# Out-projection in 24 parts, the norms' logarithms under its first part, attention behind them, score transposes four steps late, PSUM banks by age, and a reordered start

## What was changed

The out-phase is cut in 24 parts (8, 7 and 7 matmuls of each chunk) where it was cut in 16. The norms of tiles n+1 and n+2, which stood in the last slots of the in-phase, stand at the head of the out-phase: `nm`, `ln` and `xp` in part 0, `ap` in parts 3 to 6; key, query and value products begin at part 6 and the scores of unit u at part 6+u. Transposes and their copies stand four parts behind their scores. The pooling windows are put one chunk at a time. PSUM banks for a phase are ordered by when they were last taken; transposes and `pv` get one bank each, and scores a ring of four. In the first two tiles the scaled input of the pooling goes to eight buffers where it went to two, the sums of squares are added by TensorE one by one between other work, and the order of all engines is new.

```diff
@@ -108,19 +111,17 @@
             puts(p, "act", at + c, ("sq", m, 0, c))
             puts(p, "pool", at + c + 1, ("ss", m, 0, c))
     elif m < N:
-        puts(p, "pe", NM_AT, ("nm", m, 0), ("nm", n + 1, 1))
-        puts(p, "act", LN_AT, ("ln", m, 0), ("ln", n + 1, 1), ("xp", m, 0), ("xp", n + 1, 1))
         for c in range(8):
-            puts(p, "act", 9 + c, ("sq", m, 0, c))
-            puts(p, "pool", 9 + c, ("ss", m, 0, c))
-            puts(p, "dve", 17 + c // 2, ("ap", m, 0, c))
+            puts(p, "act", 15 + c // 2, ("sq", m, 0, c))
+            puts(p, "pool", 15 + c // 2, ("ss", m, 0, c))
     return p
 
 
...
+U_AT = 6
+K_AT = 6
+AP_P = 3
+OUT = 24
 
 
 def plan_out(n, N, NT):
...
+            puts(p, "pool", 15 + c // 2, ("ss", 3, 0, c))
         return p
-    if not NT <= m < N and n + 1 < N and n > 0:
-        puts(p, "pe", 0, ("nm", n + 1, 1))
-        puts(p, "act", 0, ("ln", n + 1, 1), ("xp", n + 1, 1))
+    norms = []
+    if m < N:
+        norms.append((m, 0))
+    if n + 1 < N and n > 0:
+        norms.append((n + 1, 1))
     if m < NT:
-        puts(p, "pe", 0, ("nm", m, 0))
-        puts(p, "act", 0, ("ln", m, 0), ("xp", m, 0))
-        for i, (a, b) in enumerate(PAIRS):
-            puts(p, "dve", 3 * i + 1, *windows(m, a, b))
-            puts(p, "pool", max(3 * i - 1, 0), ("x1", m, a), ("x1", m, b))
+        norms.reverse()
+    puts(p, "pe", 0, *(("nm",) + x for x in norms))
+    puts(p, "act", 0, *(("ln",) + x for x in norms), *(("xp",) + x for x in norms))
...
+            c = 7 - i
+            puts(p, "dve", 6 + 3 * i // 2 if n else 3 + 3 * i // 2, *window(m, c))
+            puts(p, "pool", 3 + 3 * i // 2 if n else 3 * i // 2, ("x1", m, c))
...
+        puts(p, "pe", K_AT, ("k", m, 0), ("q", m, 0), ("q", m, 1), ("v", m, 0), ("v", m, 1))
+        puts(p, "act", K_AT, ("ek", m, 0), ("eq", m, 0), ("eq", m, 1))
+        puts(p, "dve", K_AT, ("ev", m, 0), ("ev", m, 1))
...
-            puts(p, "act", c - 2, ("eq", m, c))
+            puts(p, "pe", c - 2 + K_AT, ("q", m, c))
+            puts(p, "act", c - 2 + K_AT, ("eq", m, c))
         for u in range(16):
             s = U_AT + u
             if u % 2 == 0 and u >= 2:
-                puts(p, "pe", s + 3, ("pv", m, u // 2 - 1))
+                puts(p, "pe", s + 4, ("pv", m, u // 2 - 1))
             puts(p, "pe", s, ("s", m, u))
-            puts(p, "dve", s + 1, ("rc", m, u))
             puts(p, "dve", s, ("b", m, u))
+            if u:
+                puts(p, "dve", s, ("rc", m, u - 1))
             puts(p, "act", s, ("x", m, u))
             puts(p, "pool", s + 1, ("nr", m, u))
-            puts(p, "pe", s + 3, ("t", m, u))
-            puts(p, "dve", s + 3, ("tc", m, u))
+            puts(p, "pe", s + 4, ("t", m, u))
+            puts(p, "dve", s + 4, ("tc", m, u))
             if u % 2 == 0 and u >= 2:
-                puts(p, "act", s + 3, ("eo", m, u // 2 - 1))
-        puts(p, "pe", U_AT + 19, ("pv", m, 7))
-        puts(p, "act", U_AT + 19, ("eo", m, 7))
+                puts(p, "act", s + 4, ("eo", m, u // 2 - 1))
+        puts(p, "dve", U_AT + 16, ("rc", m, 15))
+        puts(p, "pe", U_AT + 20, ("pv", m, 7))
+        puts(p, "act", U_AT + 20, ("eo", m, 7))
     if n + 1 < N and n > 1:
         for c in range(8):
-            puts(p, "dve", 11 + c // 2, ("ap", n + 1, 1, c))
+            puts(p, "dve", (4 if m < NT or m >= N else AP_P + 2) + c // 4, ("ap", n + 1, 1, c))
     if n >= NT:
         for d in range(7):
-            puts(p, "act", 2 * d + 2, ("sq", n, 2, d))
-            puts(p, "pool", 2 * d + 3, ("ss", n, 2, d))
...
+            puts(p, "act", 3 * d + 3, ("sq", n, 2, d))
+            puts(p, "pool", 3 * d + 4, ("ss", n, 2, d))
+        puts(p, "act", OUT, ("sq", n, 2, 7))
+        puts(p, "pool", OUT, ("ss", n, 2, 7))
     return p
 
...
-            puts(p, "pool", i - 1, ("x1", 1, a), ("x1", 1, b))
-        if i:
...
-    puts(p, "pe", 6, ("nm", 1, 1))
-    puts(p, "act", 6, ("ln", 1, 1), ("xp", 1, 1))
+            puts(p, "dve", i - 1, *windows(1, a, b))
+        at = (1, 3, 5, 6)[i]
+        puts(p, "pe", at, ("pm", 1, a), ("pm", 1, b))
+        puts(p, "act", at, ("pe", 1, a), ("pe", 1, b))
+        puts(p, "dve", at + 1, ("hp", 1, a), ("hp", 1, b))
+        puts(p, "act", at + 1, ("sq", 1, 1, a), ("sq", 1, 1, b))
+        puts(p, "pool", at + 1, ("ss", 1, 1, a), ("ss", 1, 1, b))
+    puts(p, "pe", 7, ("nm", 1, 1))
+    puts(p, "act", 7, ("ln", 1, 1), ("xp", 1, 1))
     for c in range(8):
-        puts(p, "dve", 6 + c // 4, ("ap", 1, 1, c))
+        puts(p, "dve", 7, ("ap", 1, 1, c))
...
     return p
...
-    out["pe"] += [("banks", "start"), ("nm", 0, 0), ("nm", 1, 0)]
...
-        out["pe"] += [("pm", 0, a), ("pm", 0, b)]
...
+    out["pe"] += [("banks", "start"), *adds(0, 0, *range(8)), ("pm", 0, c7), ("pm", 0, c6), *adds(1, 0, 0, 1, 2, 3),
+                  ("pm", 0, c5), ("pm", 0, c4), *adds(0, 1, c7, c6), *adds(1, 0, 4, 5, 6, 7),
+                  ("pm", 0, c3), ("pm", 0, c2), *adds(0, 1, c5, c4), ("pm", 0, c1), ("pm", 0, c0), *adds(0, 1, c3, c2, c1, c0)]
...
+    out["dve"] += [*windows(0, c7, c6), *windows(0, c5, c4), ("hp", 0, c7), ("hp", 0, c6), *windows(0, c3, c2),
+                   ("hp", 0, c5), ("hp", 0, c4), *windows(0, c1, c0), ("hp", 0, c3), ("hp", 0, c2), ("hp", 0, c1), ("hp", 0, c0),
+                   *windows(1, c7, c6), *(("ap", 0, 1, c) for c in range(8))]
+    out["pool"] += [("x1", n, c) for n in (0, 1) for c in range(7, -1, -1)]
...
-            pe, act, dve, pool = ([*late[e].get(16 + s, []), *plan[e].get(s, [])] for e in ("pe", "act", "dve", "pool"))
-            out["pe"] += [("in", t, jj)] + pe
+            pe, act, dve, pool = ([*late[e].get(OUT + s, []), *plan[e].get(s, [])] for e in ("pe", "act", "dve", "pool"))
+            out["pe"] += [("in", t, jj), *(x for x in pe if x[0] == "nm"), *(x for x in pe if x[0] != "nm")]
...
-            out["act"] += [("ig", t, jj)] + act
+            hold = s == 1 and len(ins) == 22 and t > NT
+            first = [x for x in act if x[0] in ("ln", "xp") and s < 4]
+            act = [x for x in act if x not in first]
+            if not hold and not first:
+                gate("act")
+            out["act"].append(("ig", t, jj))
+            if first:
+                out["act"] += first
+                gate("act")
+            out["act"] += act
...
+            if not hold:
+                gate("pool")
+                pend.clear()
+            pend.append((t, jj))
...
-        for s in range(16):
-            d = s // 2
-            out["pe"] += plan["pe"].get(s, []) + [("out", n, d, s % 2)]
+        for s in range(OUT):
+            d = s // 3
+            out["pe"] += plan["pe"].get(s, []) + [("out", n, d, s % 3)]
...
-            if s and s % 2 == 0:
+            if s and s % 3 == 0:
                 out["dve"].append(("fo", n, d - 1))
...
-    mixer_banks = {"start": (2, 3, 4, 5, 6, 7), "in": (6, 7), "out": (2, 3, 4, 5, 6, 7)}
-    fk = mk = 0
+    age = [0] * 8
...
+
+    def oldest(banks):
+        return sorted(range(0, banks, 2), key=lambda b: max(age[b], age[b + 1]))
 
     def take(b, key):
...
-    for s in steps["pe"]:
+        age[b] = now
+    for now, s in enumerate(steps["pe"], 1):
         if s[0] == "banks":
-            m_ring = mixer_banks[s[1]]
-            fk = mk = 0
+            order = oldest(6) if s[1] == "in" else [0, 2, 4, 6] if s[1] == "start" else [*oldest(6), 6]
+            if s[1] == "in":
+                f_ring = [b + ag for b in order for ag in range(2)]
+                m_ring = s_ring = [6, 7]
+            else:
+                f_ring = [order[0], order[0] + 1]
+                s_ring = [b + ag for b in order[1:-1] for ag in range(2)]
+                m_ring = [6, 7, *s_ring] if s[1] == "out" else s_ring + [6, 7]
+            fk = mk = sk = 0
         keys = []
         if s[0] == "in":
             for ag in range(2):
-                take(2 * (fk % 3) + ag, s + (ag,))
+                take(f_ring[2 * (fk % 3) + ag], s + (ag,))
...
             fk += 1
         elif s[0] == "out" and s[3] == 0:
-            take(fk % 2, s[:3])
+            take(f_ring[fk % 2], s[:3])
             fk += 1
+        elif s[0] in ("t", "pv"):
+            take(6 if s[0] == "t" else 7, s)
         elif s[0] == "s":
-            keys = [s + (0,), s + (1,)]
-        elif s[0] in ("k", "q", "v", "t", "pv", "o", "nm", "pm"):
+            for tb in range(2):
+                take(s_ring[sk % len(s_ring)], s + (tb,))
+                sk += 1
+        elif s[0] in ("k", "q", "v", "o", "nm", "pm"):
             keys = [s]
-        if s[0] == "nm" and s[1:] in ((0, 0), (1, 0), (0, 1)):
-            take(s[1], s)
-            keys = []
+        if s[0] == "na" and s[3] == pe_sums[s[1:3]][0]:
+            take(s[1], ("nm",) + s[1:3])
         for key in keys:
             take(m_ring[mk % len(m_ring)], key)
             mk += 1
...
+        wide = R[:, 0:8448].bitcast(F32).rearrange("p (c t) -> p c t", c=8)
...
 
```

(82 more changed lines are left out.)

94 lines of the change are left out of this document (31 added, 63 removed).

## The computation

```python
D_MODEL, BATCH, SEQ, D_FF = 1024, 8, 4096, 2816
def reference(x, ...):
    h = x
    for i in range(2):
        hn = rms_norm(h, norm_mix[i])
        if i == 0:                       # causal means over 2/4/8/16 tokens, minus hn, times a 256x256 matrix per group
            mix = pool_mixer(hn, pool_w, pool_b, pool_scale)
        else:                            # 16 heads of 64, 4 kv heads, window 128, blocks of 128, sinks, ALiBi
            mix = swa_sink_attention(hn, attn_w_qkv, attn_b_qkv, attn_sinks, attn_w_o)
        h = h + mix
        hn = rms_norm(h, norm_ffn[i])
        u = hn @ ffn_w_in[i]             # 1024 -> 2 x 2816, then a causal depthwise convolution of width 3
        a, g = split(conv3(u))
        h = h + (a * silu(g)) @ ffn_w_out[i]
    return rms_norm(h, norm_f)
```

## Where the time went without the edit

| what | before |
|---|---|
| median of 3 runs | 2603.68 us (2602.29 to 2606.78) |
| the profiled execution | 2600.64 us |
| its span, slowest core | 2599.6 us (cores 2588.8 to 2599.6) |
| TensorE matmul busy | 2380.1 us (92%), 11833 matmuls |
| VectorE busy | 1804.1 us (69%) |
| ScalarE busy | 1415.9 us (54%) |
| GpSimd busy | 1226.4 us (47%) |
| granted TensorE clock, mean of a core | 0.967 to 0.973 |
| chain of waits, by engine | PE 52%, DVE 25%, issue 12%, ACT 5%, DMA 3%, POOL 2% |

### One profiled run, no edit

How to read it: one execution, slowest core, us unless ns; L and a number is a source line. 1 busy time by engine, 2 the same in 40 slices (tenths; PEclk the granted TensorE clock), 3 DMA queues, 4 the chain that set the end, 5 groups by cost and what they waited for, 6 DMA issues and landing times.

```text
span 2599.6 us, 44978 instructions; the slowest of 8 cores (2588.8 to 2599.6 us)
## 1 busy us (share of the span) xinstructions
PE 2380.1 (92%) x11833; PEld 1067.1 (41%) x11833; DVE 1804.1 (69%) x3457; ACT 1415.9 (54%) x2753; POOL 1226.4 (47%) x1904
## 2 busy tenths in 40 slices
PE   3599988999999999999999998998999999999997
PEld 0244433444444444444444443444444444444443
DVE  4688458686867786767758768768767677677583
ACT  3456236273727365556656655665665565565352
POOL 3445447363636363444535535544544554454332
PEclk8899999999999999999999999999999999999999
DMA  9165795696969755555433534434445344335452
GB/s 241 43 146 116 181 280 152 194 215 194 209 202 207 207 163 163 181 151 156 170 114 130 195 108 144 174 127 155 150 137 185 109 143 178 121 115 173 145 178 88
DMA packets 66168, 418.74 MB, mean 161 GB/s; under 512 B 7296, under 2 KB 7424, under 8 KB 33408
## 3 DMA queue, kind: packets, MB, share of 16 engines
q1 hardware_dynamic: 59584, 376.01, 43.8%
q0 software_dynamic: 6336, 39.85, 9.8%
HBM read 404.82 MB, written 73.40 MB: 184 GB/s over the span
## 4 chain that ended last, share of the span: by engine, by line
PE 52%; DVE 25%; issue 12%; ACT 5%; DMA 3%; POOL 2%; DVEq 1%; SPq 0%; ACTq 0%; POOLq 0%
PE ps L689 20%; PE ps L701 16%; DVE acc L973 10%; DVE acc L977 9%; PE ps L739 5%; PE ps L802 4%; DVE region L1067 2%; DMA wbf<-wslot 2%; DVE hn L1037 2%; PE ps L747 2%; PE ps L777 1%; ACT acc L830 1%; PE ps L763 1%; ACT region L903 1%; POOL region L1172 1%
## 5 line engine op out<-in xcount | busy, mean ns | idle before, releaser
L689 PE MATMUL ps<-hn,wslot 128*128 128x512 bf16 x5632 | 1270.7, 382 | 38.7 <-DVE h L983 18.5
L689 PEld LDWEIGHTS ps<-hn,wslot 128*128 128x128 bf16 x5632 | 549.4, 98 | 726.1 <-issue 92.2
L830 ACT ACTIVATE acc<-ps,par_s 128x512 f32<-128x512 f32 x704 | 538.0, 773 | 441.4 <-PE ps L689 431.3
L973 DVE SCALAR_TENSOR_TENSOR acc<-ps,par_s,acc 128x512 f32<-128x512 f32 (+1 forms) x704 | 527.1, 749 | 235.1 <-ACT acc L830 196.0
L701 PE MATMUL ps<-act,wslot 128*128 128x512 bf16 x2640 | 607.7, 386 | 26.0 <-DVE h L983 20.6
L977 DVE SCALAR_TENSOR_TENSOR acc<-ps,par_s,acc 128x512 f32<-128x512 f32 (+1 forms) x704 | 526.5, 748 | 45.9 <-POOL region L1172 1.3
L1127 POOL TENSOR_TENSOR act<-acc 128x512 bf16<-128x512 f32 x330 | 368.9, 1118 | 263.5 <-ACT acc L838 259.7
L1158 POOL TENSOR_TENSOR region<-region,rec 128x1024 bf16<-128x1024 bf16 x128 | 242.3, 1893 | 335.7 <-DVE rec L1078 335.7
L701 PEld LDWEIGHTS ps<-act,wslot 128*128 128x128 bf16 x2640 | 251.2, 99 | 346.7 <-issue 74.1
L903 ACT ACTIVATE region<-region,negm 128x257 bf16<-128x257 f32 x512 | 254.7, 501 | 174.1 <-DVE negm L1067 174.0
L838 ACT ACTIVATE acc<-acc 128x512 f32<-128x512 f32 x352 | 221.4, 629 | 231.8 <-DVE acc L977 222.4
(11 more groups left out here) (64 smaller groups left out, 1512.3 us busy)
## 6 DMA issues: line engine op xcount, KB each, us to landing
wslot<-wbf SPq DMA_DIRECT2D x186, 1024.0 KB, 6.0
wslot<-wbf SPq DMA_DIRECT2D x120, 704.0 KB, 4.2
mid<-h SPq DMA_DIRECT2D x32, 512.0 KB, 7.1
h<-mid SPq DMA_DIRECT2D x8, 2048.0 KB, 11.6
out<-h SPq DMA_DIRECT2D x16, 1024.0 KB, 4.2
wbf<-wall POOLq DMA_DIRECT2D x15, 1024.0 KB, 16.6
h<-x SPq DMA_DIRECT2D x7, 2048.0 KB, 18.9
wslot<-wall POOLq DMA_DIRECT2D x11, 1024.0 KB, 17.0
```

Source lines behind the costliest of these rows:

```text
L689: m = pe.matmul(bank(s + (ag,)), w[:, kc * 512 + sub * 128:kc * 512 + sub * 128 + 128], hn_of(n)[:, kc, :], start=(kc == 0), stop=(kc == K ...
L830: a.activation(out=acc[k % NACC][:, ag, 0:512], in_=bank(key), func=AF.Identity, bias=pc(cb), scale=pc(w2)).then_inc(a_ia, 1)
L973: v.scalar_tensor_tensor(out=buf[:, ag, 1:min(to, 513)], in0=bank(key)[:, 0:min(to, 513) - 1], scalar=pc(w), in1=buf[:, ag, 1:min(to, 513) ...
```

## Forecast, written ahead of the run

The prediction took TensorE, with matmuls busy 92% of the span, to bound the kernel. Its terms, 22 + 34 + 14 + 18 + 10 - 8 = 90 us gained, gave about 2514 us, with 8 chances in 10 between 2480 and 2565.

## On the chip

The kernel now needs 4.4% less time.

Against the kernel before, the changed kernel takes 0.9557 of the time (95% interval 0.9538 to 0.9575). The profiled executions took 2488.5 us and, before, 2600.6. The prediction was 2514 us, 2480 to 2565.

A forecast was written before the change was run, and what follows sets the result against it.

The forecast's parts named there:

- The change can only win where TensorE stands idle: Whole kernel: TensorE matmuls are busy 92% of the span, so gains can come only from about 219 us idle.
- The norms under the head of the out-phase: Out-phase head: 44 matmuls cover table load, norms and scaling, gaining 22 us of the key and query products' 25.7 us wait.
- 14 for the sums of squares: Waits for sums of squares: 14 of 21.1 us go with the later norm.
- 10 for small seams: Smaller waits at the seams: about 10 us gained.
- Banks by age, 18.5 us: First in-phase slots: the 18.5 us wait for the last residual add nearly goes; 34 us together with out-phase bank waits.
- Pooling windows one at a time, most of 20.6 us: Out-phases: the 20.6 us wait for a bank behind pairs of pooling windows nearly goes; 34 us together with residual-add waits.
- First tiles, 18 us: First two tiles: pooling windows hold TensorE 30.8 us; eight buffers and a better order save 18.
- 8 us given back to a full VectorE: Attention units: TensorE needs about 2.82 us, VectorE about 2.69, almost full in few banks, so 8 us are lost.
- the rival of 1 us lost in each of 128 units (2634 us): Attention, 16 units of eight tiles: VectorE falls behind 1 us each, 128 lost against 98 gained, near 2634 us; slower 0.06.

## Afterwards

### Why the prediction was right, and what it had wrong

The change was forecast at 2514 us (2480 to 2565) from 2604; the ratio 0.9557 makes it 2488. The direction and the range held. The gain was 115 us and not 90, and part of that agreement is luck: the prediction counted waits only, and the idle time of TensorE fell by 72.9 us, less than the 90 forecast, while its busy time fell by 40.3 us, which was in no term.

The main cause of the gain is that the norms left the last slots of the in-phase and stand under the first 44 matmuls of the out-phase, with the key product behind them. Where attention runs this took away the 25.7 us that the key and query products waited for scaled input (4.6 are left), the 11.5 us of waits for sums of squares, and 10.7 us of waits for convolutions that the scalings had delayed on VectorE; and with the pauses went the slower matmuls behind them.

- **"The change can only win where TensorE stands idle": wrong.** This is the step that failed. In the attention periods TensorE's busy time fell by 26.6 us with the same matmuls. Before, its granted clock was at 0.50 there eleven times, 41.0 us in all, 38.2 of them busy, which is at most 19.1 us lost; after, never. What the other 7.5 us are is open; with the transposes one part nearer to their scores waits came back, the clock stayed at 1.00, and busy time still grew by 5.2 us. After 2.51 us of waiting the clock was 0.50 for the next 2.7 us, and eight matmuls took 3.22 us in place of 2.07.
- **The norms under the head of the out-phase (22 us for the key product's wait, 14 for the sums of squares, 10 for small seams).** Right in mechanism. The key product's wait fell by 21.1 us. The wait for sums of squares fell by 8.7 (21.1 to 12.4): what is left stands in the start, in layer 0 and in the tail. The small waits of the attention periods fell by 9, from 26.0 to 17.0 us. With the norms put back into the last slots of the in-phase and all else new the kernel took 2568.7 us, 80 us more, of which 53.5 idle and 26.2 busy in the attention periods. That is more than their waits cost before, because in the new order the first output chunk follows the in-phase at once and waits 3.33 and 2.63 us for the last gate products, which a late VectorE holds up.
- **Banks by age, 18.5 us.** Wrong cause. The wait did go, but with banks in the fixed order the kernel took 2494.9 us, only 6.4 more, and 0.8 more in the attention periods, and the wait did not return. What it hung on is how late VectorE was: the last residual add began 2.4 to 3.6 us after the last matmul of the out-phase before, and begins 0.1 us after it now, with banks in either order. Before, two scalings and an attention unit stood in front of the add; which of the two had to go was not run apart.
- **Pooling windows one at a time, most of 20.6 us.** Missed. The wait is 23.2 us after. Between two residual adds VectorE now has two windows, and the adds come 6.7 us apart where a chunk takes TensorE 4.91:

```profile
586.83 0.68 DVE L1017 TENSOR_TENSOR h<-ps,h 128x512 f32<-128x512 f32 x1
587.43 2.17 DVE L1025 TENSOR_TENSOR_SCAN region<-region,slast 128x512 f32<-128x512 f32 x1
...
590.57 1.28 DVE L1025 TENSOR_TENSOR_SCAN region<-region,slast 128x512 f32<-128x512 f32 x1
...
592.22 1.40 DVE L1046 SCALAR_TENSOR_TENSOR region<-region 128x512 bf16<-128x512 f32 x1
593.54 0.68 DVE L1017 TENSOR_TENSOR h<-ps,h 128x512 f32<-128x512 f32 x1
```

  These are VectorE's lines of one such stretch (start us, us); the wait of 4.69 us in one place became four of 0.2 to 1.8 us, 4.7 in all. Even so layer 0 gave 6.5 us: its idle time grew by 6.2 us (45.0 to 51.2) and its busy time fell by 12.7, as the clock was at 0.50 for 20.5 us where it had been 47.8. The same wait in four pieces let the clock stay up.
- **First tiles, 18 us.** Right: 262.0 us to the first out-phase became 244.5. From the first in-phase slot on, the pooling product's wait for VectorE fell from 23.5 to 5.5 us. Which of the eight buffers and the new order did it was not run.
- **8 us given back to a full VectorE, and the rival of 1 us lost in each of 128 units (2634 us).** Neither came from VectorE, which is 94% busy in nine units of attention, as forecast (2.71 us of 2.87 a unit); TensorE waits 0.4 us for it in the units of all eight periods. TensorE waits for ScalarE instead, which copies the query products out of PSUM ahead of scores and transposes: 15.7 us in 16 places, most of the 22.7 us that are left. What keeps VectorE's load harmless is in part the distance: with transposes, `pv` and their copies three parts behind the kernel took 0.9648 of before, 22 us more. The rival's fear was right in kind: with the same out-phase in 16 halves, so that four units stand in the in-phase and share two PSUM banks with transposes, it took 2635 us (1.0107), and scores waited 43.4 us for VectorE's copies.

So the parts do not add up to single gains. With 22 matmuls ahead of the key product and not 44 the kernel took 2520.3 us, 32 more; no run shows cleanly what a number between them gives, as with 30 a weight load also came late (2564.4 us). The 44 push the attention back, and in the changed kernel it is the 24 parts that give 16 units a place before the in-phase. Undone one at a time, the place of the norms is worth 80 us, the cut in 24 more than the whole change gave (147, the two shared banks included), the fourth part of distance 22 and the age of banks 6.

### What to carry to other kernels

Put work that a busy engine does for the next stage where that engine has room, and count for its old place all that it delayed, not the one product that stands behind it. A pause of TensorE costs its own length and then the slower matmuls after it: read both the idle time and the change in busy time. When moving work between stages, look at what its new neighbours share with it. Three of these kernels were decided by that: a tile load that ScalarE then waited 20.89 us for, a weight slot that a half-done chunk kept (36.3 us), and two PSUM banks for scores, transposes and `pv` (147 us slower in all).

### What the runs showed of the hardware that was not expected

- The length of a pause alone did not say how long the clock stayed low. After 4.49 us of waiting for weights (key product at part 4 of the out-phase) TensorE went on at 0.50 for 2.8 us; after 2.47 us of waiting for scalings (key product at part 3) it went on at 0.50 for 6.2 us. In the second case its matmuls were also paced by VectorE until 1655.4, so that it had small gaps. What set the length was not tried.
- A table load took 1.28 us (1283 ns on average of 33), and the logarithm began 0.01 us after it. The Trainium skill (ScalarE: Activation LUTs, section What ACT_TABLE_LOAD costs) gives the same 1283 ns and a drain of about 1.38 us beside it. The trace agrees on the load and shows no gap for the drain: the gate's activation ended at 1630.43 and the load began at 1630.45.
- VectorE's scan of 512 elements took 1.28 us in some places and 2.17 in others of the same out-phase. All ten of 2.17 us have a GpSimd operation on 512 elements running under their first 1.1 us, such as the one here under the scan at 587.43; those of 1.28 us in the same out-phases have it for 0.05 us at most. This is read from 48 scans of one core, and was not tried by a run:

```profile
587.26 1.27 POOL L1213 TENSOR_TENSOR region<-h,rst 128x512 f32<-128x512 f32 x1
```
